# Token lists of the experts by products with one-hot tables, and a reordered recurrence

## The diff under test

In the recurrence the projection of r moves from offset -11 to -10 and its mix from -10 to -9; the product rk moves to -8; GpSimd multiplies the decay E3 by aa at -7, and then KK by that at -5; both halves of NQ are masked at -2; VectorE adds to the inverse's table (T) at the end of the round; the steps of `post` take other rounds. `dve_consts` comes after the norm instead of inside it.

The scatters of token numbers, the HBM table, the memsets and stores that clear it and its fetch are gone. In their place VectorE splits each slot number into a block and a row in the block, GpSimd writes for each of 64 columns (32 groups of tokens x 2 choices) a 128x128 table that is the token's number within its group of 128, plus 1, at its row (RO), and for n >= 2 one that is 128 x the group's number (RT), VectorE writes a 128x96 table of the block (BO), and TensorE sums the 126 products in one bank; VectorE turns that into the indices XI. Empty places hold 0 there and become an index out of bounds. W0 to W2 are placed where none of these tables lies. The matmuls of `busy` stay as they are.

The diff, without declarations, and without what only drops the old table:

```diff
@@ -147,7 +149,7 @@
 
 
 
-POST = {"yc": (0, 0), "sq": (6, 9), "gv": (7, 10), "gr": (8, 11), "y1": (10, 18), "y3": (11, 22), "pg": (18, 22), "yo": (19, 23)}
+POST = {"yc": (0, 0), "sq": (7, 8), "gv": (10, 16), "gr": (11, 17), "y1": (12, 18), "y3": (13, 22), "pg": (18, 22), "yo": (19, 23)}
 LAST_POST = {"yc": (0, 0), "sq": (1, 1), "gv": (2, 2), "gr": (2, 2), "y1": (3, 3), "y3": (4, 4), "pg": (3, 4), "yo": (5, 5)}
 
 
@@ -379,8 +381,14 @@
         m = Mem(nc, "o3", ys0 + 4096, gt1)
         self.g_sp = m.new("sp", 256, F32)
         self.g_LG = m.new("LG", 144, F32)
+        m = Mem(nc, "oh", lo, lo + 32768)
+        self.RO = [m.new(f"RO{n}", 128, BF16) for n in range(64)]
+        self.RT = [m.new(f"RT{n}", 128, BF16) for n in range(64)]
+        m = Mem(nc, "bo", lo + 3 * 12288, lo + 4 * 12288)
+        self.BO = m.new("BO", 64 * 96, BF16)
         m = Mem(nc, "e", lo, hi)
-        self.W = [m.new(f"W{i}", 6144, BF16) for i in range(LANES)]
+        late = [m.new(f"W{i}", 6144, BF16) for i in range(3, LANES)]
+        self.W = [m.new(f"W{i}", 6144, BF16) for i in range(3)] + late
         self.XG = [m.new(f"XG{i}", D, BF16) for i in range(NXG)]
         self.XT = [m.new(f"XT{i}", D, BF16) for i in range(4)]
         self.h = [m.new(f"h{i}", 256, BF16) for i in range(2)]
@@ -600,8 +605,7 @@
                 self.norm_scale(v, b, i)
             if i > 0:
                 self.norm_keep(v, b, i - 1, self.R_all)
-            if i == 10:
-                self.dve_consts(v)
+        self.dve_consts(v)
 
     def pe_norm(self, e, b):
         e.wait_ge(*self.T.at("idb"))
@@ -658,8 +662,8 @@
                     x = b * 16 + j
                     e.dma_start(out=self.wbf[x * 128:(x + 1) * 128, :].rearrange("r (k n) -> r k n", k=3),
                                 in_=self.wd["w_all"][x * 128:(x + 1) * 128, :].rearrange("r (k n) -> r k n", k=3)).then_inc(*dma("w_cast", ("wc", x)))
-                if o in (-12, -10, -8):
-                    k = {-12: 1, -10: 0, -8: 2}[o]
+                if o in (-12, -9, -8):
+                    k = {-12: 1, -9: 0, -8: 2}[o]
                     ci = k * 4 + hp
                     e.wait_ge(*at("pm", k, *u))
                     e.wait_ge(*at("pc", k, *u))
@@ -685,16 +689,17 @@
                         e.wait_ge(*at("Sb", b, q - 3, 7))
                         e.wait_ge(*at("S", b, q - 3, 7))
                     e.tensor_copy(out=self.GC[q % 3][:, h * 8:h * 8 + 8], in_=self.E1[:].rearrange("p (c n) -> p c n", c=8)[:, :, 64]).then_inc(*inc("rwkv_pool", ("gc",) + u))
+                if o == -7:
+                    e.wait_ge(*at("e3", *u))
+                    if j > 0:
+                        e.wait_ge(*at("Bt", b, j - 1))
+                    e.tensor_tensor(out=self.bv[:], in0=self.E3[:], in1=self.aa[:], op=ALU.mult).then_inc(*inc("rwkv_pool", ("bv",) + u))
                 if o == -5:
                     e.wait_ge(*at("kk", *u))
-                    if j > 0:
-                        e.wait_ge(*at("Bt", b, j - 1))
-                    e.tensor_tensor(out=self.bv[:], in0=self.KK[:], in1=self.aa[:], op=ALU.mult).then_inc(*inc("rwkv_pool", ("bv",) + u))
                     e.wait_ge(*at("bv", *u))
-                    e.wait_ge(*at("e3", *u))
                     if j > 0:
                         e.wait_ge(*at("nn", b, j - 1))
-                    e.tensor_tensor(out=self.Bt[:], in0=self.bv[:], in1=self.E3[:], op=ALU.mult).then_inc(*inc("rwkv_pool", ("Bt",) + u))
+                    e.tensor_tensor(out=self.Bt[:], in0=self.KK[:], in1=self.bv[:], op=ALU.mult).then_inc(*inc("rwkv_pool", ("Bt",) + u))
                 if o == -1:
                     e.wait_ge(*at("NQ", 1, *u))
                     if j > 0:
@@ -724,11 +729,6 @@
 
     def sp_rwkv(self, e, b):
         self.pos_load(e, b, 0)
-        if b == 0:
-            e.wait_ge(*self.T.at("zi"))
-            zero = self.tokd.rearrange("(k p f) o -> k p (f o)", k=8, p=128)
-            for k in range(8):
-                e.dma_start(out=zero[k], in_=self.ZI[:]).then_inc(*self.T.dma("tok_zero", *([("tok0",)] if k == 7 else [])))
 
     def pe_rwkv(self, e, b):
         inc, at, R, RY = self.T.inc, self.T.at, self.R_m, self.R_y
@@ -860,8 +860,8 @@
                 g, tt, h = j // 8, (j % 8) // 2, j % 2
                 hp = 2 * g + h
                 sl = slice(tt * 512, (tt + 1) * 512)
-                if o in (-11, -9):
-                    k = {-11: 0, -9: 2}[o]
+                if o in (-10, -9):
+                    k = {-10: 0, -9: 2}[o]
                     w3 = self.wrkv[h][:].rearrange("p (j c n) -> p j c n", j=3, c=8)
                     project(w3[:, k], tt, ("zp", k) + u)
                 if o == -8:
@@ -1005,7 +1005,7 @@
                     else:
                         e.wait_ge(*at("A", b, j - 1))
                         e.wait_ge(*at("gc", b, j - 1))
-                        e.wait_ge(*at("Bt", b, j - 1))
+                        e.wait_ge(*at("bv", b, j - 1))
                         e.wait_ge(*at("Kt", b, j - 1))
                     e.activation(out=self.E1[:].rearrange("p (c n) -> p c n", c=8)[:, :, 1:65], in_=self.L[:].rearrange("p (c n) -> p c n", c=8), func=AF.Exp).then_inc(*done(("e1",) + u))
                     e.activation(out=self.E3[:], in_=self.L[:], func=AF.Exp, scale=-1.0).then_inc(*done(("e3",) + u))
@@ -1128,7 +1128,9 @@
                     v.wait_ge(*at("tk", *u))
                     v.wait_ge(*at("z", 1, *u))
                     v.scalar_tensor_tensor(out=self.tk[:], in0=self.tk[:], scalar=1.0, in1=self.zk[:], op0=ALU.add, op1=ALU.mult).then_inc(*done(("k2",) + u))
+                if o == -8:
                     v.wait_ge(*at("k2", *u))
+                    v.wait_ge(*at("z", 0, *u))
                     if j > 0:
                         v.wait_ge(*at("bo", b, j - 1))
                     v.scalar_tensor_tensor(out=self.rk[:], in0=self.zr[:], scalar=rw[:, 16 + hp:17 + hp], in1=self.tk[:], op0=ALU.mult, op1=ALU.mult).then_inc(*done(("rk",) + u))
@@ -1150,14 +1152,14 @@
                 if o == -5:
                     v.wait_ge(*at("ki", *u))
                     if j > 0:
-                        v.wait_ge(*at("bv", b, j - 1))
+                        v.wait_ge(*at("Bt", b, j - 1))
                         v.wait_ge(*at("A", b, j - 1))
                     v.scalar_tensor_tensor(out=self.KK[:], in0=self.zk[:], scalar=rw[:, 8 + hp:9 + hp], in1=self.ki[:], op0=ALU.mult, op1=ALU.mult).then_inc(*done(("kk",) + u))
                     v.wait_ge(*at("kk", *u))
                     v.scalar_tensor_tensor(out=RA[:, :, 0:64], in0=kc, scalar=-1.0, in1=E1[:, :, 0:64], op0=ALU.mult, op1=ALU.mult).then_inc(*done(("A",) + u))
-                if o in (-3, -2, -1):
+                if o in (-3, -2):
                     name, dst, step = ("sk", self.AQ, "AQ") if o == -3 else ("sb", self.NQ, "NQ")
-                    for half in ((0, 1), (0,), (1,))[o + 3]:
+                    for half in (0, 1):
                         v.wait_ge(*at(name, half, *u))
                         v.tensor_tensor(out=dst[j % 5][:, half * 512:(half + 1) * 512], in0=R.bank((name, half) + u)[:, :], in1=self.mask_ai[:], op=ALU.mult).then_inc(
                             *done((step, half) + u, ("free", "m", (name, half) + u)))
@@ -1195,13 +1197,6 @@
                         v.wait_ge(*at("y", b, (n - 3) // 8, (n - 3) % 8))
                     Gb = self.GC[q % 3][:].rearrange("p (h c) -> p h c", h=2)[:, :, c:c + 1].broadcast_to([128, 2, 64])
                     v.tensor_tensor(out=self.SB[(n + 1) % 4][:].rearrange("p (h v) -> p h v", h=2), in0=self.tmp[:].rearrange("p (h v) -> p h v", h=2), in1=Gb, op=ALU.mult).then_inc(*done(("Sb",) + k))
-            if level is not None and level[1] % 2 == 0 and level[1] > 0:
-                i, k = level[0], level[1] // 2
-                u = (b, i)
-                dst = self.TT[k % 2] if k < 5 else self.TTf[i % 5]
-                v.wait_ge(*at("PT", k, *u))
-                v.wait_ge(*at("T", k - 1, *u))
-                v.tensor_tensor(out=dst[:], in0=R.bank(("PT", k) + u)[:, :], in1=self.TT[(k - 1) % 2][:], op=ALU.add).then_inc(*done(("T", k) + u, ("free", "m", ("PT", k) + u)))
             if front is not None:
                 j, o = front
                 u = (b, j)
@@ -1229,6 +1224,13 @@
                     if j > 0:
                         v.wait_ge(*at("e3", b, j - 1))
                     v.tensor_tensor_scan(out=self.L[:], data0=self.c["scanmask"][:], data1=self.lw[:], initial=0.0, op0=ALU.mult, op1=ALU.add).then_inc(*done(("L",) + u))
+            if level is not None and level[1] % 2 == 0 and level[1] > 0:
+                i, k = level[0], level[1] // 2
+                u = (b, i)
+                dst = self.TT[k % 2] if k < 5 else self.TTf[i % 5]
+                v.wait_ge(*at("PT", k, *u))
+                v.wait_ge(*at("T", k - 1, *u))
```

(112 more changed lines are left out.)

## The computation

```python
h = rmsnorm(x, mix_norm_g)
cols = h @ w_in
# RWKV-7: per token, for 8 heads of 64
state = state * w_t + (state @ -kk_t) (outer) (kk_t * a_t) + v_t (outer) k_t
y_t = state @ r_t                       # then group norm, bonus, gate
y_mla = causal latent attention, 8 heads of 64 (+32 rotary)
merged = gate_rw * (y_rw @ w_branch_rw) + gate_mla * (y_mla @ w_branch_mla)
x = x + merged @ w_out
# hierarchical mixture: best of 4 groups, then the 2 best of its 8 experts per token
order = jnp.argsort(e_flat)             # tokens grouped by expert, in padded blocks
yb = (silu(gt) * up) @ w_down[e]        # gt, up = split(xblk @ w_gu[e])
x = x + sum over the token's 2 choices of w * yb
out = rmsnorm(x, final_norm_g)
```

## Baseline

| what | value |
|---|---|
| median of 3 runs (3055.8 to 3208.5) | 3190.3 us |
| the profiled execution: its time, its span | 3051.43 us, 3049.9 us |
| busy, share of the span: PE, DVE, ACT, POOL | 74%, 53%, 52%, 26% |
| largest share in the chain that ended last: PE | 8% |
| DMA queue software_dynamic: packets, share of 16 engines | 130576, 28.9% |

### Profiler output for the unedited kernel

How to read it: one execution, slowest core, us unless ns; L and a number is a source line. 1 busy time by engine, 2 the same in 40 slices (tenths; PEclk the granted TensorE clock), 3 DMA queues, 4 the chain that set the end, 5 groups by cost and what they waited for, 6 DMA issues and landing times. The chain is left out here.

```text
span 3049.9 us, 71157 instructions; the slowest of 8 cores (2990.9 to 3049.9 us)
## 1 busy us (share of the span) xinstructions
PE 2264.0 (74%) x23389; PEld 1195.6 (39%) x23389; DVE 1609.9 (53%) x2800; ACT 1598.5 (52%) x2992; POOL 792.1 (26%) x1059
## 2 busy tenths in 40 slices
PE   4778787688889986577788868888998528888700
PEld 2444444334334453344444433333445314444300
DVE  5667777544424354666577755333434413434378
ACT  4666565358873342366466636887333224444433
POOL 2334333110001011233343311000101244445253
PEclk9799999699999997789799969999999759999955
DMA  7525233121015269433422312000527997656599
GB/s 169 71 58 86 44 65 61 23 23 11 5 70 71 21 166 167 46 64 65 64 52 57 61 23 27 8 5 31 70 22 173 83 244 232 237 201 210 213 300 314
DMA packets 177357, 298.36 MB, mean 98 GB/s; under 512 B 114018, under 2 KB 122178, under 8 KB 170992
## 3 DMA queue, kind: packets, MB, share of 16 engines
q0 software_dynamic: 130576, 172.06, 28.9%
q1 hardware_dynamic: 46432, 121.76, 16.0%
HBM read 409.85 MB, written 117.74 MB: 173 GB/s over the span
## 5 line engine op out<-in xcount | busy, mean ns | idle before, releaser
L1475 ACT ACTIVATE m_PT<-ps 128x512 bf16<-128x512 f32 (+3 forms) x640 | 290.9, 539 | 51.2 <-PE ps L1455 28.9
L1464 PE MATMUL ps<-m_PT,m_V 128*128 128x512 bf16 (+3 forms) x640 | 225.6, 355 | 70.5 <-ACT m_PT L1475 54.8
L1555 PE MATMUL ps<-p_hT,gw_wg 128*128 128x512 bf16 x1024 | 234.8, 383 | 7.4 <-DVEq L463 7.4
L1453 PE MATMUL ps<-m_QT,m_KT 128*128 128x512 bf16 (+3 forms) x640 | 221.3, 353 | 0.1
L744 PE MATMUL ps<-p_hT,rk_wrkv 128*128 128x512 bf16 x768 | 204.4, 414 | 19.7 <-DVE r_NQ L1162 12.9
L1945 PE MATMUL ps<-e_W,e_XT 128*128 128x512 bf16 x760 | 189.1, 394 | 27.7 <-DMA e_W<-wbf,e_WI 18.7
L1596 DVE SCALAR_TENSOR_TENSOR g_t<-g_t,ps 128x512 f32<-128x512 f32 x128 | 88.0, 688 | 200.6 <-PE ps L1560 189.4
L1583 ACT ACTIVATE g_t<-ps 128x512 f32<-128x512 f32 x128 | 76.4, 597 | 216.0 <-PE ps L1555 215.9
L2080 DVE CAST e_Y<-ps 128x512 bf16<-128x512 f32 x95 | 65.7, 692 | 186.9 <-PE ps L1968 123.9
L1515 POOL DMA_DIRECT2D gw_wg<-w_in x16 | 14.3, 892 | 564.0 <-PE ps L1565 394.5
L1855 POOL DMA_INDIRECT tokd<-c_TID,c_SR x64 | 64.4, 1006 | 369.1 <-DVE c_W L1799 354.0
(11 more groups left out here) (346 smaller groups left out, 5915.4 us busy)
## 6 DMA issues: line engine op xcount, KB each, us to landing
wbf<-w_all POOLq DMA_DIRECT2D x32, 1536.0 KB, 11.1
ysd<-e_Y SPq DMA_DIRECT2D x95, 256.0 KB
n_x<-x SPq DMA_DIRECT2D x32, 512.0 KB, 9.3
g_x<-x SPq DMA_DIRECT2D x32, 512.0 KB
x1s<-o_acc SPq DMA_DIRECT2D x32, 512.0 KB, 13.3
e_XA<-x1s SPq DMA_DIRECT2D x32, 512.0 KB
out<-f_OT SPq DMA_DIRECT2D x32, 512.0 KB
gw_wg<-w_in POOLq DMA_DIRECT2D x32, 256.0 KB, 5.0
```

Of the source, the lines that this page charges most:

```text
L1453: ins = e.matmul(out=pt[:, c0:512], lhsT=self.KTm[h % 2][:, kb * 128:(kb + 1) * 128], rhs=self.QT[h % 2][:, qt * 512 + c0:(qt + 1) * 512], ...
L1464: e.matmul(out=po[:, c0:512], lhsT=V[:, kb, h // 2, h % 2 * 64:h % 2 * 64 + 128], rhs=self.PT[n % NPT][:, c0:512], start=kb == 0, stop=kb ...
L1475: e.activation(out=self.PT[n % NPT][:, c0:512], in_=self.R_s.bank(("s", b, n))[:, c0:512], func=AF.Exp, scale=ATT_SCALE).then_inc(*inc("at ...
L1555: ins = e.matmul(out=pt[:, :], lhsT=w[:, c, :], rhs=hTv[:, c, sl], start=c == 0, stop=c == 7)
```

## Measured

Change in run time: -5.6%.

| | before | after |
|---|---|---|
| median of 4 runs | 3123.05 us (3047.69 to 3208.5) | 2916.11 us (2870.0 to 3024.14) |
| profiled execution, slowest core's span | 3049.9 us | 2868.4 us |
| ratio, 95% interval | | 0.9436 (0.9346 to 0.9525) |

What follows compares the result with a forecast made beforehand. It took the recurrence as bound by a chain of small products held up by queues, and TensorE as unfed at the experts' start. 17 plus 38 us made 55 of 3051, 1.8%; from median 3190.3 to 3133 us, range 2960 to 3180.

Steps and rivals of the forecast that it cites:

- The change removes scatters, drain and fetch: Start of the experts: the list steps go, VectorE's work replaces them, and row gathers begin 10 us earlier; 17 us counted.
- 0.3 us a link, 38 us: Recurrence: moved zr, a later table addition and one GpSimd product off the path save this over 128 links.
- a risk to the link: Recurrence: mask operations gathered before U could hold up each link; part of the slower case at 0.8 us a link.
- The experts' start: 17 us: Start of the experts: row gathers near 2463, 10 us earlier, and the first row gather's 13.82 us shortened by perhaps half.
- GpSimd's comparisons mostly run ahead: Start of the experts: GpSimd's table comparisons were taken to be mostly done ahead of VectorE's replacement work; no separate size.
- weight gathers 20 us earlier: Start of the experts: weight gathers begin near 2447, which shortens the first row gather's 13.82 us by perhaps half.
- The strongest way to the other side: Recurrence: later additions delay doubling products and masks hold up links; 100 us cost less the 17, time 3270 us.
- The unread products: Recurrence: products whose results nothing reads stay in the kernel and cap the gain of 38 us; no size of their own.

## Looking back

### Why the prediction named the right direction and missed the size

The main cause of the outcome, and of its size: the change took out 64 scatters of 4-byte token numbers, which had stretched the other transfers of the two out stages, where each sequence's result is written and its tokens are routed. The out stages became 59 us shorter, and the sum held nothing for that. With the scatters alone put back into the changed kernel, the out stages went from 153.4 and 118.3 us to 193.1 and 134.2 us, 56 us more. The ratio to before went from 0.9436 to 0.9795, but not by the out stages alone: the experts, where GpSimd in that run has both the tables and the last scatters to do, became 46.5 us longer, 20 us beyond the kernel before. The other large gain, the recurrence's order, was foreseen in kind: alone it gave a ratio of 0.9853 and 54 us in the two recurrences.

The forecast was 55 us less, a ratio of 0.982, and a time of 3133 us with a range from 2960 to 3180; it gave 0.50 to a change within 2% and 0.42 to one that is faster by more. Measured were 2916.11 us and 0.9436, 181 us between the profiled executions. Of the 217 us between the two times, 67 are the median of before itself, 3190.3 us over three runs and 3123.05 over four; the rest is gain that the sum did not hold.

- **"The change removes scatters, drain and fetch", counted only at the start of the experts.** This is the step that failed. The sum held 17 us for the lists and nothing, without a reason, for the out stages in which the scatters ran. By themselves the scatters look cheap: one is issued every 1.24 us, and their queue has 0.9% of the DMA time in the second out stage. Their cost lay in the others' packets, 306 ns each before and 137 ns after on the slowest cores, at equal number and bytes. The page before hinted at it. Two of its 40 slices, the 16th and the 32nd, one in each out stage, have DMA at 9 tenths at 167 and 83 GB/s, while the last two, in the final stage, have 9 tenths at 300 and 314 GB/s:

```profile
DMA  7525233121015269433422312000527997656599
GB/s 169 71 58 86 44 65 61 23 23 11 5 70 71 21 166 167 46 64 65 64 52 57 61 23 27 8 5 31 70 22 173 83 244 232 237 201 210 213 300 314
```

- **Which property of the scatters.** Scatters of 512-byte rows, equally many, left the out stages at 155.2 and 118.3 us. Four-byte writes kept 512 bytes apart cost 9 and 2 us, four-byte writes side by side 40 and 16 us. So it is small writes, and most of all small writes close together; not their number, nor GpSimd's issuing. The run with the writes apart also spreads the table over 64 MB, so it doesn't separate the same 512 bytes from a wider neighbourhood; and that several writes to one neighbourhood wait for each other is a guess that no run shows. The page "DMA: Bandwidth & Descriptors" of the Trainium skill, section Specifications, says that below 512 bytes the DMA engine does a read-modify-write. The trace agrees as far as rows of 512 bytes were harmless and rows of 4 were not; sizes between were not tried.
- **The recurrence: 0.3 us a link, 38 us.** Right in kind, too small. A link, from one chunk's state to the next one's, gained 0.37 us in the first sequence and 0.45 in the second, 53 us together: from 6.58 and 6.74 us to 6.21 and 6.29. With the new order alone the links were already 6.24 and 6.20 us. The second recurrence gained 8 us more ahead of its first link, which the new order alone does not give; what does is open.
- **Which move of the recurrence.** The forecast named three: the mix of r moved to a round in which VectorE has no part of a link, the addition to the inverse's table put last in the round, and one of GpSimd's products made beforehand. Undone one at a time they cost 3 to 6 us a sequence, and so did masking both halves of NQ in one round, which the forecast had counted as a risk to the link and which in fact shortened the way from U to the sum (1.73 us, 1.84 without it). No main one is seen among them, but single runs scatter by as much. GpSimd's product, taken for a part of the link, is none: put back, it left the links at 6.36 and 6.29 us, beside 6.32 and 6.30.
- **The experts' start: 17 us.** Row gathers were forecast 25 us into the stage and came at 25.6. Weight gathers were forecast 9 us into it and came at 21.6, because "GpSimd's comparisons mostly run ahead" failed: the last group of 16 can only start when the last slots are known, and took 0.7 or 0.8 us each, the slowest over 3. First up-projections came 15 us sooner in the median core. That this is near the 17 is in part luck: 7 of the 17 us rested on weight gathers 20 us earlier, which came 9 us earlier, and between the slowest cores, one of which the sum was worked out on, the first up-projections are only 8 us apart. The idle time before the fetch of the lists, 22.69 us of the chain, is itself an effect of the small writes that lie close together: GpSimd stood idle behind the last scatter for 25.2 us in the median core before and for 30.5 us with the scatters put back, but for 3.9 us with rows of 512 bytes and 4.0 us with the four-byte writes apart. The 12 us that the later slots gained besides are measured and not explained.
- **The strongest way to the other side**, a link 0.8 us longer, did not occur in any run.
- **The unread products**, which the forecast said would cap the recurrence's gain, stayed in both kernels, and no run took them out; what they cost is open.

### What to carry to other kernels

A transfer of a few bytes is not priced by its own share of a queue: compare the time that equal packets of the other queues take with and without it, and ask for every small scatter what else moves at that time. Where DMA is busy for 90% of a stage at a quarter to about half of the rate that it reaches elsewhere (83 and 167 against 300 GB/s here), writes of a few bytes close together are the first thing to look for. Rows of 512 bytes spared the others' packets here, but not GpSimd's time for issuing them. In a kernel of fixed rounds, moves of single operations gave 3 to 6 us each here; a shorter wait in one place was partly given back in the next, so the period of the chain is the measure, not a row of waits.

### What the runs showed of the hardware

64 scatters of 128 four-byte numbers made the other queue's packets slower (252 against 148 ns in the first out stage, mean packet of the median core, while the packet in the middle of the order stayed at 159 ns) and cost 56 us in two stages; the same scatters with 512-byte rows cost 2 (151 ns), and with the four-byte numbers 512 bytes apart 11 (175 ns). Behind the last of the close ones GpSimd stood idle for 30.5 us before its next indirect transfer, behind the last of the wide ones for 3.9 us.

GpSimd's 128x128 comparison took 0.71 or 0.79 us, and 2.39 to 3.68 us while VectorE worked on two operands from SBUF. The timeline of the kernel after, GpSimd first and then VectorE (start us, us, engine, line, operation, out<-in, count):

```profile
2298.64 0.71 POOL L1860 TENSOR_SCALAR oh_RT<-c_iota,c_row 128x128 bf16<-128x128 f32 x1
2299.43 0.79 POOL L1861 TENSOR_SCALAR oh_RO<-c_iota,c_row,c_own 128x128 bf16<-128x128 f32 x1
2300.30 2.39 POOL L1860 TENSOR_SCALAR oh_RT<-c_iota,c_row 128x128 bf16<-128x128 f32 x1
...
2305.30 3.68 POOL L1860 TENSOR_SCALAR oh_RT<-c_iota,c_row 128x128 bf16<-128x128 f32 x1
2309.05 3.48 POOL L1861 TENSOR_SCALAR oh_RO<-c_iota,c_row,c_own 128x128 bf16<-128x128 f32 x1
```

```profile
2299.83 2.28 DVE L2056 TENSOR_TENSOR e_sp<-c_EQ,e_po 128x2048 f32<-128x2048 bf16 x1
2302.21 2.29 DVE L2058 TENSOR_REDUCE e_sb<-e_sp 128x64 f32<-128x2048 f32 x1
...
2305.05 6.86 DVE L2065 TENSOR_TENSOR bo_BO<-c_iota,e_bi 128x1536 bf16<-128x1536 f32 x4
```

The comparison that starts at 2300.30 ends at 2302.69, just after the product of two tables does (2302.11); beside the sum over one table (2302.21 to 2304.50) the comparisons take 0.71 and 0.79 us again; the two beside the four comparisons of VectorE take over 3 us. The page "SBUF — State Buffer" of the Trainium skill, section "Who interferes with whom", says that a VectorE instruction with two inputs from SBUF contends with a GpSimd instruction that reads SBUF, for a port pair that one of them holds for its whole instruction. The trace agrees. It is part of what put the first weight gather at 21.6 us: the two long comparisons took 7.2 us where 1.5 would have done.
